# Redistributing modulation dot products, angle work, PSUM banks and wide blocks in a two-layer hybrid decoder trunk

### What does this kernel compute?

```python
def reference(x, c, positions, ...):
    cond = jax.nn.silu(c)
    for l in range(DEPTH):
        mod = cond @ ada_w[l] + ada_b[l]
        sh1, sc1, g1, sh2, sc2, g2 = jnp.split(mod, 6, axis=-1)
        h = rmsnorm(x, norm1_g[l]) * (1.0 + sc1[:, None]) + sh1[:, None]
        x = x + g1[:, None] * token_mixer(h, positions, w_in[l], ret_gn_g[l], sinks[l], w_out[l])
        h = rmsnorm(x, norm2_g[l]) * (1.0 + sc2[:, None]) + sh2[:, None]
        x = x + g2[:, None] * peer(h, peer_wq[l], peer_k1[l], peer_k2[l], peer_u[l], peer_v[l])
    return rmsnorm(x, final_g)

def peer(h, wq, k1, k2, u, v):      # in essence
    q = h @ wq                      # per head: two halves, scores against two sets of 128 keys
    experts, gates = top16 of the sums of the two top16 lists, softmax over them
    act = gelu(h . u[experts])      # per token: 8 heads x 16 experts
    return (act * gates) . v[experts]
```

### What does the change do?

Of the twelve modulation dot products that layer 0 places in the expert stage, nine instead of six go between the late U blocks and three instead of six into the output stage; none is left behind its block 60 (before: blocks 119, 120 and 124). One dot product of the first stage moves from the output projection to projection block 28. The attention angles are made at projection blocks 8 and 9 instead of 13 and 14, ahead of the retention's rotations at blocks 9 to 12. U blocks 73 and 74 write to PSUM banks 4 and 5 instead of 1 and 0, and blocks 73 to 76 wait for the block four before them to be evicted, instead of two before. The late wide form begins at block 77 instead of 81, in both layers; the gate groups are spaced over 49 blocks instead of 50, and the first one waits until bank 5 has been evicted. The square sums of the norms are added in the order 0, 2, 4, 6, 7.

```diff
@@ -72,15 +72,15 @@
 MOD_FIRST = 2 * KC
 MOD_GROUP = 4
 MOD_WQ = tuple(B_WQ + m for m in (1, 2, 3, 4, 5, 6, 8, 10, 12, 14))
-MOD_AT = ((16, 18, 19, 21, 23, 25, 27, 30, 31, 32, 33, 37, 38, 39, 40, 41, 42, 43, 44, 45, 47, 49, 51, 52, 53, 54) + MOD_WQ,
+MOD_AT = ((16, 18, 19, 21, 23, 25, 27, 28, 30, 31, 32, 33, 37, 38, 39, 40, 41, 42, 43, 44, 45, 47, 49, 51, 52, 53) + MOD_WQ,
           (5, 7, 9, 11, 12, 13, 14, 16, 18, 19, 21, 23, 25, 27, 29, 30, 31, 32, 42, 43, 47, 49, 51, 52) + MOD_WQ[:8])
 ROTATE_AT = ((9, 10, 11, 12), (4, 6, 8, 10))
 SWAP_BEHIND = ((12, 12, 14, 15), (5, 7, 9, 11))
 RET_AT = (14, 10)
-ANGLE_AT = 13
+ANGLE_AT = 8
 PE_GROUP = 3
 MOD_WIN = tuple(len(at) for at in MOD_AT)
-MOD_V_AT = ((86, 92, 98, 104, 110, 116) + tuple(N_U + m for m in (4, 10, 60, 119, 120, 124)), ())
+MOD_V_AT = ((84, 88, 92, 96, 100, 104, 108, 112, 116) + tuple(N_U + m for m in (4, 31, 60)), ())
 MOD_L = (MOD_FIRST, MOD_FIRST + MOD_WIN[0] + len(MOD_V_AT[0]))
 assert MOD_L[1] + MOD_WIN[1] + len(MOD_V_AT[1]) == DEPTH * N_MOD
 assert MOD_L[1] == N_MOD + 2 * KC and not MOD_WIN[0] % 2
@@ -140,8 +140,9 @@
 M_PROD = N_U1 + 6
 N_PROD = N_U - M_PROD
 FIRST_U = range(TOK_AT - 1, N_U1)
-LATE_U = range(81, 123)
+LATE_U = range(77, 123)
 WIDE_U = tuple(FIRST_U) + tuple(LATE_U)
+SEAM_BANK = {N_U1 + 2: 4, N_U1 + 3: 5}
 assert G_FIRST < LATE_U[0] and N_U1 % 4 == 3 and LATE_U[0] % 4 == 1 and (LATE_U[-1] + 1) % 4 == 3
 EU = (1, 6, 7, 0)
 
@@ -172,7 +173,7 @@
 
 def gate_after(b):
 
-    return G_FIRST + b * 50 // N_GATE
+    return G_FIRST + b * 49 // N_GATE
 
 
 def dot_at(j):
@@ -491,7 +492,7 @@
                                         mod_load(MOD_FIRST + a)
                             load(src, m // RING, m % RING, base, l)
                             mods_behind(m)
-                            if l == 0 and m == ANGLE_AT + 7:
+                            if l == 0 and m == ANGLE_AT + 12:
                                 sp.wait_ge(trig_made, 2)
                                 sp.dma_start(trig_dram, words(W_TRIG, 4 * SEQ)).then_inc(trig_out, 16)
                             for g in range(N_ROT):
@@ -863,7 +864,8 @@
                     if m - 1 in FIRST_U:
                         nc.scalar.activation(acts[:, m - 1:m, 0:nd], bank(EU[(m - 1) % 4])[:, 0:nd], ACT.Gelu).then_inc(out_taken, 1)
                     if m - 1 in LATE_U:
-                        act.wait_ge(producted, l * N_PROD + m - M_PROD - 2)
+                        if m > M_PROD + 2:
+                            act.wait_ge(producted, l * N_PROD + m - M_PROD - 2)
                         nc.scalar.activation(acted[:, (m - 1) % 2:(m - 1) % 2 + 1, 0:nd], bank(EU[(m - 1) % 4])[:, 0:nd],
                                              ACT.Gelu).then_inc(out_taken, 1)
                     if m < M_PROD:
@@ -873,7 +875,7 @@
                             act.wait_ge(producted, l * N_PROD + m - M_PROD - 1)
                         o = acted[:, m % 2:m % 2 + 1, 0:nd]
                     if m not in WIDE_U:
-                        nc.scalar.activation(o, bank(E[m % 2])[:, 0:nd], ACT.Gelu).then_inc(out_taken, 1)
+                        nc.scalar.activation(o, bank(SEAM_BANK.get(m, E[m % 2]))[:, 0:nd], ACT.Gelu).then_inc(out_taken, 1)
                     if m == 2:
                         copy_scores(3)
                     if m in (TOK_COPY_AT, TOK_COPY_AT + 1):
@@ -1595,7 +1597,7 @@
                     last.then_inc(ssq_ready, 1)
 
             def square_sums(q):
-                for k in (0, 2, 6, 4, 7):
+                for k in (0, 2, 4, 6, 7):
                     if k < 6:
                         pe.wait_ge(sq_paired, 3 * (q - 1) + k // 2 + 1)
                     square_sum(q, k)
@@ -1865,7 +1867,8 @@
                         project_wide(l, m, m, m > LATE_U[0], LATE_U[0], len(FIRST_U))
                     else:
                         project(l * N_BLOCKS + B_U + m, l * EV + E_U + m, m % RING, nd=DENSE,
-                                behind=3 if after_first in (1, 2) or after_late in (1, 2) else 2,
+                                behind=3 if after_first in (1, 2) or after_late in (1, 2) else 4 if after_first in (3, 4, 5, 6) else 2,
+                                to=SEAM_BANK.get(m),
                                 then=last_half if after_first == 1 else last_late_half if after_late == 1 else None)
                     if m == TURN_AT:
                         pe.wait_ge(gates_ready, l + 1)
@@ -1880,6 +1883,7 @@
                         if gate_after(b) == m:
                             if b == 0:
                                 pe.wait_ge(choices_ready, 2 * (l + 1))
+                                pe.wait_ge(out_taken, l * EV + E_U + N_U1 + 4)
                             gate(b)
 
                 nd = DENSE
```

### What does the profiler show before the change?

One profiled execution on the slowest core, in us unless ns is written; L12 is line 12 of the kernel. 1 busy time (PEld: TensorE's weight loads), 2 busy tenths in 40 slices (PEclk: granted clock), 3 DMA queues, 4 the chain that ended last, 5 costly groups with the idle time before them and its releaser, 6 DMA issues.

```text
span 1953.7 us, 37815 instructions
## 1 busy us (share of the span) xinstructions
PE 1903.8 (97%) x13826; PEld 1832.1 (94%) x13826; DVE 1723.0 (88%) x3225; ACT 1238.1 (63%) x2323; POOL 498.0 (25%) x350
## 2 busy tenths in 40 slices
PE   6999999999999999999999999999999999999998
PEld 6899999999999999999988898999999999999998
DVE  7788888999788899999988978899988888999997
ACT  3478545666899755555455775466669995555554
POOL 0000000000566444455200000000016553545550
PEclk8999999999999999999999999999999999999999
DMA  8776775666565699999867756656665558999994
GB/s 334 244 249 215 260 237 174 205 204 200 202 203 184 237 375 375 370 382 373 316 225 256 251 173 213 227 187 204 203 207 165 170 163 305 378 368 369 367 375 168
DMA packets 139941, 503.73 MB, mean 258 GB/s; under 512 B 16632, under 2 KB 17272, under 8 KB 139304
## 3 DMA queue, kind: packets, MB, share of 16 engines
q1 hardware_dynamic: 115048, 411.95, 61.2%
q0 software_dynamic: 24768, 90.19, 11.8%
HBM read 496.69 MB, written 1.57 MB: 255 GB/s over the span
## 4 chain that ended last, share of the span: by engine, by line
PE 71%; DVE 20%; ACT 5%; issue 3%; DMA 1%; SPq 1%; DVEq 0%; ACTq 0%
PE ps L1893 19%; PE ps L1889 12%; DVE w_lo L919 7%; PE ps L1574 6%; PE ps L1493 6%; PE ps L1489 5%; PE ps L1490 5%; PE ps L1578 3%; PE ps L1486 3%; PE ps L1849 2%; ACT w_hi L596 2%; PE ps L1776 1%; PE ps L1620 1%; DVE hot L1232 1%; DVE hot L1224 1%
## 5 line engine op out<-in xcount | busy, mean ns | idle before, releaser
L596 ACT CAST w_hi<-raw 128x1024 fp32r<-128x1024 f32 x664 | 696.8, 1049 | 658.7 <-PE ps L1889 249.5
L919 DVE TENSOR_TENSOR w_lo<-raw,w_hi 128x1024 fp32r<-128x1024 f32 x664 | 811.0, 1222 | 151.6 <-ACT w_hi L596 147.5
L1574 PE MATMUL ps<-h_both,w_hi 128*128 128x432 f32 x1712 | 373.2, 359 | 0.0
L571 POOL TENSOR_SCALAR hot<-con,rt 128x128 f32<-128x128 f32 x162 | 194.1, 1208 | 622.5 <-DVE neg L1404 518.2
L1574 PEld LDWEIGHTS ps<-h_both,w_hi 128*128 128x128 f32 x1712 | 305.6, 188 | 10.0
L1489 PE MATMUL ps<-h_both,w_hi 128*128 128x256 f32 (+1 forms) x920 | 224.3, 284 | 3.0 <-ACT big L876 2.2
L1578 PEld LDWEIGHTS ps<-h_both,w_lo 128*128 128x128 f32 x1712 | 223.4, 191 | 3.0 <-DVE w_lo L919 0.7
L1578 PE MATMUL ps<-h_both,w_lo 128*128 128x216 f32 x1712 | 224.0, 273 | 0.0
L1490 PE MATMUL ps<-h_both,w_hi 128*128 128x256 f32 (+1 forms) x920 | 220.3, 280 | 0.0
L1893 PE MATMUL ps<-p_both,w_hi 128*128 128x432 f32 x992 | 214.8, 358 | 1.4 <-DVE p_both L1329 1.4
L1893 PE MATMUL ps<-h_both,w_hi 128*128 128x432 f32 x960 | 207.7, 358 | 0.0
(11 more groups left out here) (234 smaller groups left out, 2902.1 us busy)
## 6 DMA issues: line engine op xcount, KB each, us to landing
raw<-in_u SPq DMA_DIRECT2D x256, 512.0 KB, 3.6
raw<-in_v SPq DMA_DIRECT2D x256, 512.0 KB, 6.3
raw<-in_win SPq DMA_DIRECT2D x104, 512.0 KB, 4.4
hot<-in_ada SPq DMA_DIRECT2D x62, 512.0 KB, 4.6
big<-in_ada SPq DMA_DIRECT2D x34, 512.0 KB, 6.7
raw<-in_wq SPq DMA_DIRECT2D x32, 512.0 KB, 4.8
raw<-in_wout SPq DMA_DIRECT2D x16, 512.0 KB, 4.4
big<-in_decay SPq DMA_DIRECT2D x2, 1536.0 KB, 7.9
```

What stands on the lines that cost most here:

```text
L571: last = nc.gpsimd.tensor_scalar(hot2[:, b % 2, t, :], iota, rt[:, 1, col], rt[:, 2, col], ALU.is_equal, ALU.mult)
L596: nc.scalar.copy(w_hi[:, j % 2, :], raw[:, j, :]).then_inc(hi_ready, 1)
L919: tt(w_lo[:, j % 2, :], raw[:, j, :], w_hi[:, j % 2, :].bitcast(F32), ALU.subtract).then_inc(lo_ready, 1)
L1574: mm(o[:, 0:2 * DENSE].rearrange("p (a t) -> p a t", a=2), w_hi[:, s, P * k:P * (k + 1)], h_both[:, :, k, 0:DENSE], start=(k == 0), stop=F ...
```

### How long did it take before?

| what | value |
|---|---|
| median of 3 runs | 1952.38 us (1952.11 to 1953.32) |
| the profiled execution: its own time, its span | 1955.57 us, 1953.7 us |
| busy over the span: TensorE, its weight loads | 1903.8 us (97%), 1832.1 us (94%) |
| busy over the span: VectorE, ScalarE, GpSimd | 1723.0 us (88%), 1238.1 us (63%), 498.0 us (25%) |
| 525 to 550 us (layer 0, gates between U blocks), busy of 25.00 us | TensorE 24.68, ScalarE 23.73, VectorE 21.06 |
| 500 to 650 us, the same stage, TensorE busy of 150 us | 147.46 |
| 675 to 950 us (layer 0, output stage), VectorE busy of each 25 us | 22.86 to 24.17 |
| 50 to 75 us and 75 to 100 us (layer 0, around the V projections), TensorE and VectorE busy | 23.77 and 16.06; 23.68 and 21.23 |

### What happened to the run time?

Change in run time: +0.21%.

The changed kernel took 1957.57 us (median of 13 runs, 1955.87 to 1960.71) beside 1953.15 us for the kernel before (median of 13 runs; one of them took 3727.35 us, without which the median is 1953.10). The ratio is 1.0021, 95% interval 1.0014 to 1.0028, so 2.7 to 5.5 us slower. The profiled executions have spans of 1958.9 and 1953.7 us, 5.2 us apart. The changed kernel's is the slowest of its 13 runs (1960.71 us), so a wait that stands in its trace need not stand in every execution.

The account below looks back on a forecast made before the run. TensorE was taken to bound the kernel, busy 97% of the span. Gains of 5.7 us less 0.8 us for added work between the gates gave 4.9 us faster, 1947.5 us, range 1944.8 to 1950.6.

Parts of the forecast that it names:

- its leaving the output projection: Output projection: the dot product that leaves it may free half of a 0.9 us wait, 0.4 us.
- The three more dot products between the gates: Gate stage, ScalarE busy 23.73 of 25 us: these and eight more evictions there were taken to cost 0.8 us.
- The output stage's end: Layer 0: without a 1.13 us dot product ahead of the additions TensorE awaits, its 1.0 us wait goes.
- The wide form: Eight late U blocks made wide, each 2.57 us against 2.68 for a narrow one, save about 0.9 us.
- The seam: Each layer's block 73 starts at once with banks 4 and 5, winning 1.9 of 2.2 us waited for ScalarE's evictions.
- The V projections' waits: Two waits for low weights, 2.5 us, taken to stand near blocks 14 and 15; moving the angles gives back 1.5 us.
- The strongest way to slower: Only the seam's 1.9 us arrive; three dot products cost TensorE 3.4 us, angles delay rotations by 2.5 us: 1956.4 us.

### Why was the prediction wrong?

The prediction was 1947.5 us, 4.9 us faster; the change made the kernel 0.21% slower (0.14 to 0.28%), about 4 us. Two parts that the prediction gave no price made the loss, one of about 3.5 and one of about 3.3 us, and the gains were smaller than forecast. With the second part mended and the first left in, the kernel stood 0.8 us above the kernel before, so all other parts together gave back about 2.7 us (an estimate from the measured ratios, whose intervals leave some 2 us either way), where the prediction's sum was 4.9. A kernel with both parts mended was not run.

- **The main cause, part one: the gate groups' spacing.** The prediction took 0.8 us off for more work between the gates and never asked what spacing the 27 groups over 49 blocks instead of 50 does. That one number alone, put into the kernel before, made it 0.18% slower (0.09 to 0.26%), 3.5 us: 2.4 us between blocks 81 and 127 of layer 0 and 1.0 us in layer 1. It puts four pairs of groups on neighbouring blocks where there were three, and three of the four at or next to a dot product, before one. Layer 1, which has no dot product there, shows the price of one pair more, 1.0 us; that the other 1.4 us of layer 0 come from the dot products is argued, not shown. TensorE's waits for VectorE's one-hot tiles went from 0.5 to 3.4 us.
- **The main cause, part two: the dot product that came to projection block 28.** The prediction counted what its leaving the output projection frees (0.4 us; the wait of 0.9 us did go) and not where it went. There it waits 2.84 us for its row to land, in front of the last rotation, and TensorE waits 3.02 us for that rotation; its clock then fell to the 1.2 GHz level, which makes the loss at that place 4.4 us. With the rotation put ahead of that dot product and nothing else changed, the kernel took 1954.61 us, 0.04% above the kernel before (-0.05 to +0.13%), which is 0.17% or 3.3 us less than the change (1 to 5.5 us by the two intervals).
- **The three more dot products between the gates: about the price given.** The prediction took off 0.8 us for them and for eight more evictions. From block 81 to 127 of layer 0 two executions with nine dot products there took 149.03 and 149.40 us, three with six, under the same spacing and wide form, 148.08 to 148.59: 0.4 to 1.3 us more. Putting the expert stage's dot products back where they had been did not make the changed kernel faster (0.23% above the kernel before, against 0.21%), as the traces have it because 1.0 us at the output stage's end came back.
- **The output stage's end: right.** The wait of 1.0 us for the additions behind a dot product went with it, and it returned when the dot product did.
- **The wide form: right in mechanism, not shown in the total.** A gate-free wide block took 2.62 to 2.64 us and a narrow one 2.74. Alone, the form won 0.3 and 0.4 us on blocks 77 to 80 of the two layers, against 0.9 us forecast in all; blocks 81 to 127 then took 0.1 and 0.3 us more, and the total could not be told from the kernel before (0.9995, 0.9986 to 1.0003).
- **The seam: right on the banks, but blind to the next load.** The prediction counted 1.9 us for both layers, as block 73 no longer waits for its bank. In layer 1 blocks 71 to 76 took 0.96 us less, as forecast. In layer 0 block 76 began 0.95 us sooner as well, but then the raw block 77 was not there: it came behind two modulation rows in the loading queue, which had stood for the tail tokens' choices, and landed 19.5 us after block 71's first matmul (18.1 in the kernel before, 14.1 in layer 1, where no rows are ahead of it). TensorE waited 2.15 us, and the six blocks took 1.06 us more. In three other kernels with the new banks they took 19.19 to 19.63 us there, in four with the old banks 19.23 to 19.55, so layer 0's half of the gain did not come through. That a later load of the two rows would give it back was not tried.
- **The V projections' waits: the wrong cause.** The prediction read 2.5 us off one execution, put them down to the angles beside them, and expected 1.5 us from moving these. In that execution both waits stand behind retention rotations that had waited 1.42 and 1.35 us for a DMA, and the angles come only after them. In three other kernels with the angles in the old place the waits were 1.1 to 1.3 us, in four with the angles moved 1.4 to 1.7; in each of these four the first is 1.13 or 1.14 us long, behind the moved angles, and in the three others 0.67 to 0.91. So no gain shows; what the move did to the whole time was not isolated.
- **The strongest way to slower** named 1956.4 us, near the outcome, by three dot products between the gates passing whole to TensorE (3.4 us) and rotations made late by the angles (2.5 us). A late rotation did come, but through one dot product's late row, not through the angles, and the dot products between the gates cost 0.4 to 1.3 us; the spacing is not in it. Its nearness is luck.

The order of the square sums was not isolated either.

### What carries over to other kernels?

When work is moved, price the place it comes to, not only the one it leaves: look there for what stands behind it on an in-order engine, and for whether its data has landed by then. A constant that looks like bookkeeping (here the spacing of 27 groups) sets where bursts coincide; list the places before and after, and compare the engines' sum of work in the crowded blocks, not in the mean of the stage. Before a wait is counted as a gain, see whether it stands in more than one execution, what the engine that ended it had itself waited for, and whether what comes next has landed by the earlier time.

### What did the runs show of the hardware that was not expected?

A stop of TensorE cost more than its length. In the changed kernel 3.02 us of waiting at the attention scores were followed by a granted clock of 0.50 from 134 to 136 us and 0.78 from 136 to 138, and the place lost 4.37 us in all. In the changed kernel with the expert stage's dot products put back, a wait of 2.81 us at the same place was followed by 0.50 from 132 to 136 us and 0.58 to 138, and the same four blocks took 5.37 us more than in the kernel before. With the wait gone, none of this was lost: the four blocks took 12.48 us, 0.35 more than before.
